# Gate products moved to the early heads of a sparse-attention stage

## The chip, the cores and the metric

One core of one Trainium2 chip runs the whole program. The metric is the device time of one launch in microseconds (us): the median of several runs. Beside it there is one profiled execution, from which all rows come.

## The reference, cut to what matters

The program computes two transformer-like blocks. The change lies in the second block, in the sparse attention over 1024 tokens (8 heads of 64, one shared key and value head) and in a projection that is worked on beside it:

```python
proj = h @ w_in[l]
u, q, k, v, qi, ki, wi, gates = jnp.split(proj, IN_SPLITS, axis=-1)   # gates: 2 * 1024 columns
...
iscore = jnp.where(visible[None], iscore, -jnp.inf)
_, idx = lax.top_k(iscore, k_sel)          # 256 keys of each query
logits = einsum('bhqk', q, k[idx]) * a_scale     # masked where invalid
o = softmax(logits) @ v[idx]
...
merged = sigmoid(g_ssm) * (y_ssm @ w_proj_ssm) + sigmoid(g_att) * (y_att @ w_proj_attn)
```

The gate columns `g_ssm` and `g_att` depend on `h` alone. They are needed only in the merge, after the attention.

## The kernel before, in words

The program is a row of stages, each with its own instruction streams for the five engines, which meet only through semaphores. The change is in `stage_sparse` (L2738), which runs from about 2466 to 2882 us of the span; the merge (`stage_merge`, L2973) follows it.

**Heads.** The stage treats eight tiles of 128 queries with 8 heads each: 64 steps, which the code and this text call heads 0 to 63. A tile `i` sees `(i+1)*128` keys. The order of the tiles is `turns` (L2761): 0, 1, 7, 6, 5, 4, 3, 2. So heads 0 to 7 have 128 keys, 8 to 15 have 256, 16 to 23 have 1024, 24 to 31 have 896, 32 to 39 have 768, 40 to 47 have 640, 48 to 55 have 512 and 56 to 63 have 384.

**TensorE, one head** (`values`, L2813): wait for the head's exponentials; transposes T of the probabilities (L2821), one for each 128 keys; the logits of the head two further on (L2797); a part of a gate product (L2809); wait for the copy of the transposes; the product with the values (L2831). Every eighth head an output is transposed too (L2839). Logits contract over 64 channels (64 rows of the array), and the products with the values are 64 columns wide.

**Gate products.** 26 of them (`gate_tasks`, L2769; six were done in an earlier stage). One is 8 products of 128x128 by 128x512, each of which is two instructions in the trace. Before, each head n below 52 carries half a product (L2825), k = 0 to 3 in even heads and 4 to 7 in odd heads, so that a line L2809 of a head stands for 8 instructions. All go into PSUM bank 7, so a product's first instruction waits until ScalarE has evicted the one before (L2807, L2874). SyncE stores each evicted product and then fetches a further weight slice of 512 KB into one of two buffers (L2777 to L2784).

**VectorE.** For each head it adds the mask to the logits and takes the maximum (`attend`, L2948 and L2950), which releases ScalarE's exponential (L2855). Between the heads it works through the choice of the 256 keys (`choose`, L2931): for each of three pairs of tiles (7 and 6, 5 and 4, 3 and 2) a search bit by bit, 32 units of two counting passes (L2897) each, and last the mask itself (`masked`, L2917). The units of pair g are spread over heads 16g to 16g+15, so the last two bit units and the mask come right after the attend of heads 15, 31 and 47, and the next attend is queued behind them.

**ScalarE, one turn n** (L2876): copy of the transposes of head n-1 (L2863), exponential of head n, and a gate eviction when one is due.

Of the kernel before, what the change touches and what calls it, by code (L numbers as in the profile page):

```python
# [30 lines left out]
HEADS, HD = 8, 64  # L31
# [2706 lines left out]
def stage_sparse(e):  # L2738
# [29 lines left out]
    s_gh, s_gw, s_gst = e.s_gh, e.s_gw, [e.sem(f"sp_gst{i}") for i in range(2)]  # L2768
    gate_tasks = [(c, n) for c in range(2 * KD) for n in range(2) if n or c >= SCAN_GATES]  # L2769
    GN = len(gate_tasks)  # L2770
    with nc.Block() as block:  # L2771
        @block.sync
        def _(sp):
            def load(c):
                at = 512 + RN + c * P
                sp.dma_start(wg[:, c % 2], w_in[:, :, at:at + P]).then_inc(s_gw[c % 2], 16)
            for q, (c, n) in enumerate(gate_tasks):  # L2777
                sp.wait_ge(s_gev, q + 1)
                sp.dma_start(e.gates_dram[c, :, n * 512:(n + 1) * 512], go[:, q % 2]).then_inc(s_gst[q % 2], 16)
                if n and c + 2 < 2 * KD:  # L2780
                    load(c + 2)
                if q in (GN // 2, GN // 2 + 4):
                    g = (q - GN // 2) // 4
                    sp.dma_start(e.w_proj[:, g], e.in_[("w_proj_ssm_2", "w_proj_attn_2")[g]][0].rearrange("(k p) n -> p k n", p=P)).then_inc(e.s_wproj[g], 16)  # L2784
            for i in range(2):
                sp.wait_ge(s_gst[i], 16 * GN // 2)

        @block.tensor
        def _(pe):
            def logits(n):  # L2790
                a, i, h = heads[n]
                hh = slice(64 * (h % 2), 64 * (h % 2) + 64)
                if n >= 2:
                    pe.wait_ge(s_pm, n - 1)
                for c in range(0, (i + 1) * P, 512):
                    w = min(512, (i + 1) * P - c)
                    ins = nc.tensor.matmul(ps[:, 2 * (n % 2) + c // 512, 0:w], e.hd[hh, h // 2, i * P:(i + 1) * P], e.hd[hh, KB, c:c + w], start=True, stop=True)  # L2797
                ins.then_inc(s_lg, 1)

            def gates(q, half):  # L2800
                c, n = gate_tasks[q]
                if q == 0 and half == 0:
                    pe.wait_ge(s_gh, 16)
                if half == 0 and (n == 0 or c < SCAN_GATES):
                    pe.wait_ge(s_gw[c % 2], 16 * (c // 2 + 1))
                if q and half == 0:
                    pe.wait_ge(s_gev, q)  # L2807
                for k in range(4 * half, 4 * half + 4):
                    ins = nc.tensor.matmul(ps[:, 7, :], wg[:, c % 2, k], hT[:, k, n * 512:(n + 1) * 512], start=(k == 0), stop=(k == KD - 1))  # L2809
                if half == 1:  # L2810
                    ins.then_inc(s_gmm, 1)

            def values(n):  # L2813
                a, i, h = heads[n]
                pe.wait_ge(s_ex, n + 1)
                if n >= 1:
                    pe.wait_ge(s_pT, n)
                if h >= 2 and a >= 1:
                    pe.wait_ge(s_o, a)
                for b in range(i + 1):  # L2820
                    ins = nc.tensor.transpose(ps[:, 4 + b // 4, (b % 4) * P:(b % 4 + 1) * P], pr[:, n % 2, b * P:(b + 1) * P], e.ident)  # L2821
                ins.then_inc(s_tr, 1)
                if n + 2 < len(heads):
                    logits(n + 2)
                if n // 2 < GN:  # L2825
                    gates(n // 2, n % 2)
                pe.wait_ge(s_pT, n + 1)
                if h == 0 and a >= 1:
                    pe.wait_ge(s_on, a)
                for b in range(i + 1):  # L2830
                    ins = nc.tensor.matmul(ps[:, 6, h * HD:(h + 1) * HD], pT[:, n % 2, b], e.rv[:, b, 0:HD], start=(b == 0), stop=(b == i))  # L2831
                ins.then_inc(s_pv, 1)

            def output(a, n):

                pe.wait_ge(s_on, a + 1)
                pe.wait_ge(s_pT, n)
                for k in range(4):
                    ins = nc.tensor.transpose(ps[:, 4, k * P:(k + 1) * P], on[:, a % 2, k * P:(k + 1) * P], e.ident)  # L2839
                ins.then_inc(s_ot, 1)  # L2840

            logits(0)
            logits(1)
            for n in range(len(heads)):
                values(n)
                if n > HEADS and n % HEADS == 1:
                    output(n // HEADS - 1, n + 1)
            output(TL - 1, len(heads))

        @block.scalar  # L2850
        def _(act):
            def softmax(n):
                a, i, h = heads[n]
                act.wait_ge(s_pm, n + 1)
                nc.scalar.activation(pr[:, n % 2, 0:(i + 1) * P], pr[:, n % 2, 0:(i + 1) * P], ACT.Exp, bias=sm[:, a % 2, 1, h:h + 1],  # L2855
                                     scale=HD ** -0.5, accum_out=sm[:, a % 2, 2, h:h + 1]).then_inc(s_ex, 1)

            def turned(n):
                a, i, h = heads[n]
                act.wait_ge(s_tr, n + 1)  # L2860
                if n >= 2:
                    act.wait_ge(s_pv, n - 1)
                nc.scalar.activation(pT[:, n % 2, 0:i + 1], ps[:, 4:6, :].rearrange("p a (b c) -> p (a b) c", c=P)[:, 0:i + 1], ACT.Copy).then_inc(s_pT, 1)  # L2863

            def output(a):
                act.wait_ge(s_ot, a + 1)
                i = turns[a]
                nc.scalar.activation(e.yaT[:, :, i * P:(i + 1) * P], ps[:, 4, :].rearrange("p (a b) -> p a b", b=P), ACT.Copy).then_inc(s_o, 1)

            def gates(q):  # L2870
                act.wait_ge(s_gmm, q + 1)
                if q >= 2:
                    act.wait_ge(s_gst[q % 2], 16 * (q // 2))
                nc.scalar.activation(go[:, q % 2], ps[:, 7, :], ACT.Copy).then_inc(s_gev, 1)  # L2874

            for n in range(len(heads) + 1):  # L2876
                if n >= 1:
                    turned(n - 1)
                if n < len(heads):
                    softmax(n)  # L2880
                if n >= 2 and n % 2 == 0 and n // 2 <= GN:
                    gates((n - 2) // 2)
                if n > HEADS and n % HEADS == 2:
                    output(n // HEADS - 1)
            output(TL - 1)
# [367 lines left out]
def stage_ffn_down(e):  # L3253
# [27 lines left out]
    with nc.Block() as block:  # L3281
# [72 lines left out]
        def _(dve):  # L3354
# [58 lines left out]
STAGES = [stage_entry, stage_da_project, stage_da, stage_gdn_project, stage_gdn, stage_gdn_out,  # L3413
          stage_out_router, stage_choose, stage_experts, stage_between, stage_project2,
          stage_ssm, stage_glu, stage_sparse,
          stage_merge, stage_out2, stage_ffn_up, stage_ffn_down]

# [57 lines left out]
```

## Time and profile before

| what | value |
|---|---|
| median of 3 runs | 3933.43 us (3932.34 to 3933.57) |
| the profiled execution | 3939.54 us |
| its span, first to last instruction | 3937.7 us |
| granted TensorE clock, mean over the span | 0.948 |
| PE busy | 3623.9 us (92%) |
| PEld busy | 1910.6 us (49%) |
| DVE busy | 1520.3 us (39%) |
| ACT busy | 759.4 us (19%) |
| POOL busy | 368.3 us (9%) |

PE is TensorE's matmul side, PEld its weight load, DVE is VectorE, ACT ScalarE, POOL GpSimd. The clock is given as a share of 2.4 GHz: 0.50 is 1.2 GHz. The engines' shares are averages over stages with different limits, so they say little about one stage; the rows below are from inside it. Start times are microseconds from the span's start. In a timeline row the second figure is the busy time of the merged instructions, the last matmul's modelled drain included; the distance between two starts is what a step really takes from its engine.

### The profile page before, as it was taken

To read this page: it belongs to the slowest core of one execution; us is meant where nothing else is said; L and a number is where in the kernel's file an instruction comes from. 1 tells how busy PE (TensorE), PEld (TensorE's weight loads), DVE (VectorE), ACT (ScalarE), POOL (GpSimd) and SP (SyncE) were. 2 spreads that over 40 slices of the span, in tenths; PEclk is the share of its full clock that TensorE was granted. 3 is DMA by queue.
4 is the path that set the end of the run, shared out by engine and by line. 5 is a ranking of instruction groups with operands and counts; after the bars stand their busy time and mean duration, and the time that the engine had idled before them with its cause. 6 is when DMAs were issued, how large, how long until landed. Compare 5 with 4: busy or idle time off the path is not lost. (4 is left out here: it accounts for less than half of the span.)

```text
span 3937.7 us, 32752 instructions
## 1 busy us (share of the span) xinstructions
PE 3623.9 (92%) x12692; PEld 1910.6 (49%) x12692; DVE 1520.3 (39%) x2703; ACT 759.4 (19%) x1408; POOL 368.3 (9%) x347
## 2 busy tenths in 40 slices
PE   7998999987889499999987999889999899999999
PEld 3445656544765344444433664345544444444444
DVE  3526662576333400001008563978521322222420
ACT  2004451442431000000002223223220111111000
POOL 0000000014620000000001020000000122221000
PEclk8999998988989699999988999889999999999999
DMA  6400000014332598888844032112132111110300
GB/s 241 142 9 23 1 1 14 30 58 120 87 124 96 176 347 311 316 318 322 309 154 186 0 64 83 51 30 75 33 112 96 43 43 43 43 50 30 144 22 32
DMA packets 200718, 431.22 MB, mean 110 GB/s; under 512 B 71561, under 2 KB 125993, under 8 KB 187761
## 3 DMA queue, kind: packets, MB, share of 16 engines
q1 hardware_dynamic: 191154, 397.85, 29.2%
q0 software_dynamic: 8272, 29.38, 2.5%
q8 instruction: 92, 1.51, 0.2%
q10 hardware_dynamic: 1152, 2.10, 0.1%
q14 instruction: 48, 0.39, 0.0%
HBM read 380.04 MB, written 48.07 MB: 109 GB/s over the span
## 5 line engine op out<-in xcount | busy, mean ns | idle before, releaser
L1820 PE MATMUL psum<-arena 128*128 128x512 f32 x1536 | 673.1, 596 | 5.5 <-DMA arena<-in_w_gate_dram 3.1
L3165 PE MATMUL psum<-arena 128*128 128x512 f32 x1232 | 531.5, 594 | 5.7 <-DVE arena L3223 4.1
L1820 PEld LDWEIGHTS psum<-arena 128*128 128x128 f32 x1536 | 290.4, 191 | 365.5 <-issue 362.5
L3165 PEld LDWEIGHTS psum<-arena 128*128 128x128 f32 x1232 | 234.4, 191 | 302.2 <-issue 294.5
L3319 PE MATMUL psum<-arena 128*128 128x512 f32 x528 | 228.6, 595 | 3.6 <-PEq L3138 3.6
L2809 PE MATMUL psum<-arena 128*128 128x512 f32 x416 | 201.7, 629 | 0.1
L742 PE MATMUL psum<-arena 128*128 128x512 f32 (+1 forms) x512 | 198.2, 543 | 1.1 <-PEq L456 1.1
L2897 DVE TENSOR_SCALAR_CACHE_REDUCE arena<-arena 128x1024 f32<-128x1024 f32 (+2 forms) x192 | 173.7, 943 | 1.9
L477 PE MATMUL psum<-arena 64*128 64x512 f32 (+1 forms) x384 | 156.1, 551 | 11.1 <-ACT arena L531 10.2
L3319 PEld LDWEIGHTS psum<-arena 128*128 128x128 f32 x528 | 100.3, 190 | 132.0 <-issue 131.8
L2113 PE MATMUL psum<-arena 128*128 128x512 f32 (+1 forms) x384 | 162.1, 582 | 0.0
L3234 DVE TENSOR_TENSOR arena<-arena,psum 128x512 f32<-128x512 f32 x44 | 30.3, 688 | 305.7 <-PE psum L3165 305.7
L742 PEld LDWEIGHTS psum<-arena 128*128 128x128 f32 x512 | 97.1, 191 | 96.3 <-issue 93.0
L1911 DVE SCALAR_TENSOR_TENSOR arena<-psum,arena 128x1024 f32<-128x1024 f32 x16 | 20.6, 1285 | 309.8 <-PE psum L1820 309.8
L3154 POOL TENSOR_TENSOR arena<-arena 128x512 f32<-128x512 f32 x22 | 28.7, 1304 | 1153.1 <-issue 783.3
L350 PE MATMUL psum<-arena 128*128 128x512 f32 (+1 forms) x320 | 127.8, 555 | 1.9 <-PEq L154 1.9
L2809 PEld LDWEIGHTS psum<-arena 128*128 128x128 f32 x416 | 77.9, 197 | 103.8 <-issue 102.3
L2113 PEld LDWEIGHTS psum<-arena 128*128 128x128 f32 x384 | 88.8, 233 | 68.5 <-issue 55.6
L1577 PE MATMUL psum<-arena 128*128 128x512 f32 x256 | 114.3, 607 | 1.8 <-PEq L1438 1.8
L1897 DVE TENSOR_TENSOR arena<-arena,psum 128x1024 f32<-128x1024 f32 x16 | 19.6, 1223 | 242.5 <-PE psum L1820 242.5
L3008 PE MATMUL psum<-arena 128*128 128x512 f32 x256 | 112.2, 601 | 0.9 <-PEq L2771 0.9
L3071 PE MATMUL psum<-arena 128*128 128x512 f32 x256 | 110.1, 592 | 2.4 <-PEq L2984 2.4
(514 smaller groups left out, 4674.2 us busy)
## 6 DMA issues: line engine op xcount, KB each, us to landing
arena<-in_w_gate_dram SPq DMA_DIRECT2D x32, 2048.0 KB, 7.4
arena<-in_w_up_dram SPq DMA_DIRECT2D x32, 2048.0 KB, 9.1
arena<-in_w_down_dram SPq DMA_DIRECT2D x32, 2048.0 KB, 8.0
arena<-in_w_mod_dram SPq DMA_DIRECT2D x12, 2048.0 KB, 9.5
arena<-gd_rows SPq DMA_DIRECT2D x56, 256.0 KB, 4.3
arena<-in_w_in_dram SPq DMA_DIRECT2D x22, 512.0 KB, 4.3
arena<-in_w_ffn_gate_dram SPq DMA_DIRECT2D x11, 1024.0 KB, 5.4
arena<-in_w_ffn_up_dram SPq DMA_DIRECT2D x11, 1024.0 KB, 5.4
```

The source lines that it names most:

```text
L350: ins = nc.tensor.matmul(e.ps[:, i % 4, 0:n], w[:, c % 2, k, m * P:(m + 1) * P], e.hT[:, k, s:s + n], start=(k == 0), stop=(k == KD - 1))
L477: ins = nc.tensor.matmul(ps[:, 3 * m + j, 0:n], e.qT[64 * m:64 * m + 64, h, t * P:(t + 1) * P], e.kT[64 * m:64 * m + 64, h, c:c + n], star ...
L742: ins = nc.tensor.matmul(e.ps[:, i % 4, 0:n], w[:, (m // 2) % 2, k, (m % 2) * P:(m % 2 + 1) * P], e.hT[:, k, s:s + n], start=(k == 0), sto ...
L1577: ins = nc.tensor.matmul(ps[:, 2 * (t % 2) + j, :], cat(k)[:, t * P:(t + 1) * P], w[:, k, j * 512:(j + 1) * 512], start=(k == 0), stop=(k ...
L1820: ins = nc.tensor.matmul(ps[:, banks + j, :], lhs[:, k], W[n][:, h, k % 4, j * 512:(j + 1) * 512], start=(k == 0), stop=(k == KD - 1))
L2113: ins = nc.tensor.matmul(ps[:, BANK(i), 0:n], lhs, w[:, (c + 2) % 3, k, 0:n], start=(k == 0), stop=(k == KD - 1))
L2809: ins = nc.tensor.matmul(ps[:, 7, :], wg[:, c % 2, k], hT[:, k, n * 512:(n + 1) * 512], start=(k == 0), stop=(k == KD - 1))
L2897: nc.vector.tensor_scalar((rank, equal)[j][:, 0:(i + 1) * P], B(i), bound[:, j:j + 1], 0.0, ALU.is_ge, ALU.add, accum_out=count[:, j:j + 1 ...
L3008: ins = nc.tensor.matmul(ps[:, 2 * (i % 4) + g, :], wp[:, g, k, m * P:(m + 1) * P], y[:, k, n * 512:(n + 1) * 512], start=(k == 0), stop=( ...
L3071: ins = nc.tensor.matmul(ps[:, 2 * (t % 4) + j, :], e.merged[:, k, t * P:(t + 1) * P], w[:, k, j * 512:(j + 1) * 512], start=(k == 0), sto ...
L3165: ins = nc.tensor.matmul(out(q), left[:, k], right[:, k], start=first and k == 0, stop=last and k == 3, skip_group_check=not first)
L3319: ins = nc.tensor.matmul(ps[:, bank + t, :], left(c)[:, tok(t)], right(c), start=first and c == 0, stop=c == KC - 1, skip_group_check=not ...
```

## The change

Heads 0 to 19 carry a whole gate product each (both halves), heads 20 to 31 half a product each, and heads 32 to 63 none. The same 26 products are computed in the same order, stored by the same transfers. ScalarE evicts a product in the turn after the head that completed it.

```diff
@@ -2768,6 +2768,9 @@
     gate_tasks = [(c, n) for c in range(2 * KD) for n in range(2) if n or c >= SCAN_GATES]
     GN = len(gate_tasks)
+    EARLY = 2 * HEADS + 4
+    halves = lambda n: ((n, 0), (n, 1)) if n < EARLY else (divmod(n + EARLY, 2),)
+    ready = lambda n: n if n < EARLY else (n + EARLY) // 2 if (n + EARLY) % 2 else None
@@ -2822,8 +2825,9 @@
                 if n + 2 < len(heads):
                     logits(n + 2)
-                if n // 2 < GN:
-                    gates(n // 2, n % 2)
+                for q, half in halves(n):
+                    if q < GN:
+                        gates(q, half)
                 pe.wait_ge(s_pT, n + 1)
@@ -2878,8 +2882,8 @@
                 if n < len(heads):
                     softmax(n)
-                if n >= 2 and n % 2 == 0 and n // 2 <= GN:
-                    gates((n - 2) // 2)
+                if n >= 1 and ready(n - 1) is not None and ready(n - 1) < GN:
+                    gates(ready(n - 1))
                 if n > HEADS and n % HEADS == 2:
```

## Rows read from the trace of the kernel before

**Rows 1.** Timeline of PE, heads 0, 1, 3, 11 and 12, 14 and 15
```profile
2475.01 0.33 PE L2831 MATMUL psum<-arena 128*128 128x64 f32 x2
...
2475.79 3.70 PE L2809 MATMUL psum<-arena 128*128 128x512 f32 x8
2479.33 0.33 PE L2831 MATMUL psum<-arena 128*128 128x64 f32 x2
...
2486.31 0.33 PE L2821 MATMUL psum<-arena 128*128 128x128 f32 x1 [1.43 <-ACT arena L2855]
...
2541.92 0.55 PE L2831 MATMUL psum<-arena 128*128 128x64 f32 x4
...
2543.26 3.70 PE L2809 MATMUL psum<-arena 128*128 128x512 f32 x8
...
2560.05 0.55 PE L2831 MATMUL psum<-arena 128*128 128x64 f32 x4
...
2562.67 3.70 PE L2809 MATMUL psum<-arena 128*128 128x512 f32 x8
```

**Rows 2.** Timeline of DVE, attends of heads 15 and 16
```profile
2559.03 0.42 DVE L2948 CUSTOM_DVE_ANT_0 arena<-psum,arena 128x256 f32<-128x256 f32 x1
...
2580.08 1.22 DVE L2948 CUSTOM_DVE_ANT_0 arena<-psum,arena 128x1024 f32<-128x1024 f32 x1
```

**Rows 3.** Timeline of PE, starts of heads 16, 19 and 20
```profile
2582.82 1.97 PE L2821 MATMUL psum<-arena 128*128 128x128 f32 x8 [16.06 <-ACT arena L2855]
...
2613.71 1.04 PE L2821 MATMUL psum<-arena 128*128 128x128 f32 x8
...
2621.87 1.04 PE L2821 MATMUL psum<-arena 128*128 128x128 f32 x8
```

**Rows 4.** Groups by line in the stage: gate evictions on ACT
```profile
L2874 ACT ACTIVATE arena<-psum 128x512 f32<-128x512 f32 x26 | 15.4, 594 | 49.9 <-PE psum L2809 49.7
```

**Rows 5.** DMA issues of the stage's first 64 us, KB, us to landing
```profile
arena<-in_w_in_dram SPq DMA_DIRECT2D x4, 512.0 KB, 4.3
```

**Rows 6.** Timeline of PE: starts of heads 32 and 48, head 63's values
```profile
2716.32 0.87 PE L2821 MATMUL psum<-arena 128*128 128x128 f32 x6
...
2826.97 0.61 PE L2821 MATMUL psum<-arena 128*128 128x128 f32 x4
...
2878.62 0.88 PE L2831 MATMUL psum<-arena 128*128 128x64 f32 x6 [0.58 <-ACT arena L2863]
```

**Rows 7.** Timeline of DVE, attends of heads 33, 34, 41, 42, 47, 48
```profile
2720.70 0.96 DVE L2948 CUSTOM_DVE_ANT_0 arena<-psum,arena 128x768 f32<-128x768 f32 x1
...
2725.21 0.96 DVE L2948 CUSTOM_DVE_ANT_0 arena<-psum,arena 128x768 f32<-128x768 f32 x1
...
2778.16 0.82 DVE L2948 CUSTOM_DVE_ANT_0 arena<-psum,arena 128x640 f32<-128x640 f32 x1
...
2782.53 0.82 DVE L2948 CUSTOM_DVE_ANT_0 arena<-psum,arena 128x640 f32<-128x640 f32 x1
...
2809.98 0.83 DVE L2948 CUSTOM_DVE_ANT_0 arena<-psum,arena 128x640 f32<-128x640 f32 x1 [2.18 <-PE psum L2797]
...
2822.90 0.69 DVE L2948 CUSTOM_DVE_ANT_0 arena<-psum,arena 128x512 f32<-128x512 f32 x1
```

**Rows 8.** Stretches: length, PE busy (instructions), granted clock, DMA share, GB/s
```profile
2487.30:2490.60 3.30, 3.30 (x5) 0.50 0.00 0
...
2582.80:2588.40 5.60, 5.58 (x12) 0.50 0.52 140
2588.40:2592.80 4.40, 4.40 (x6) 0.50 0.00 0
...
2853.00:2876.00 23.00, 21.95 (x125) 1.00 0.03 12
614.60:619.60 5.00, 5.00 (x47) 1.00 0.00 2
621.00:643.00 22.00, 22.00 (x104) 0.50 0.00 1
```

## The prediction

> **What bounds the kernel now.** The page's shares (PE 92% of the span) say only that PE is the engine to watch, so I went on to the stage itself: first the timeline of PE head by head, then that of DVE, then the granted clock by stretches.
>
> Heads 0 to 15 are bound by DVE. Its two bit units and an attend take 5.9 to 6.1 us a head, while PE has some 4.4 to 4.9 us of work and stands idle before most transposes, 1.43 us in the row shown [rows 1]. After head 15's attend the last units and the mask of the first pair are queued on DVE, so head 16's attend starts 21.05 us later [rows 2] and PE waits 16.06 us for it [rows 3].
>
> From head 16 to the end PE is bound by its own work: transposes follow the values of the head before with no idle but the copies of an output. The stage has 162.3 us from head 32's transposes to head 63's values [rows 6].
>
> The clock matters as much. It is 0.50 after PE's idle times, even a short one within the first heads, and after the 16 us [rows 8]. From 2582.8 PE is busy without a gap, on transposes, logits (64 rows of the array) and then gate products, and the clock stays at 0.50 for 5.6 us of the first two and 4.4 us of the third; then it is full. Elsewhere 22 us of unbroken 128x16 matmuls run at 0.50 [rows 8]. Heads without gates kept a full clock, but with PE 95% busy and after a stretch at full [rows 8].
>
> **Part 1, heads 0 to 15 (slower).** Half a product is 3.54 us of PE (2475.79 to 2479.33), a whole one 7.08. Between two heads' gate products lie 0.78 us with one key block, 1.34 with two, and 2.62 once the logits are 1024 wide (heads 14 and 15) [rows 1]. Head 0 gets 3.54 more, so head 1's gate product starts at 2479.3. From there: 14 products x 7.08 = 99.1, six gaps of 0.78 = 4.7, six of 1.34 = 8.0, two of 2.62 = 5.2, one output with its copy, estimated at 1.4 from four transposes and a copy of the size of [rows 4]. A product also has to wait until ScalarE has evicted the one before, 0.594 us [rows 4], against a gap of 0.78: I take 0.1 for each of 8 heads, 0.8 (bounds 0 and 0.6 a head, 20 heads: 12 us). Head 15's product then starts at 2598.5, and PE is ready for head 16 after 7.08 + 0.39, at 2606.0.
>
> DVE, now with time to spare, is no longer the later one: head 15's logits stand before head 13's product, at 2579.1, and today it is 23.8 us from that attend (2559.03) to head 16's transposes (2582.82), which gives 2602.9 [rows 2, 3]. So the wait of 16.06 us is gone, and still head 16 starts 2606.0 - 2582.8 = **23.2 us later**: PE's new work there, 16 x 3.54 = 56.6, is more than twice the idle time that it fills.
>
> Weight slices: in products 2 to 5 one is fetched after each eviction and is wanted one product later. From the end of a product that leaves 7.08 + 2 x 0.8, and eviction, two issues and the landing of 4.3 us [rows 5] take about 6 of these 8.7 us. Taken at 0; up to 5 us in all if landings double.
>
> **Part 2, heads 16 to 19 (slower).** Four more halves, 14.2 us. PE comes to head 16 without the idle, so its clock is full: today the transposes of head 16 take 1.97 us for 1.04, and the head 13.2 (with its logits and products) where head 19, the same size, takes 8.16 [rows 3]. That is 5.0 back. **+9.2.** Heads 20 to 31 keep their half each: 0, since PE alone bounds them today and its work there is unchanged. Sum so far **+32.4**.
>
> **Part 3, heads 32 to 63 (the doubtful one).** Twenty halves leave: 70.8 us of PE. The naive sum would be 32.4 - 70.8 = -38, and it fails twice.
>
> First, DVE. Its cadence with two bit units is 4.51 us a head for 768 keys, 4.37 for 640, and 12.92 for head 47 with the mask behind it [rows 7]. PE without gates needs (110.65 - 16 x 3.54) / 16 = 3.4 us a head at full clock [rows 6]. So DVE would bound heads 32 to 47: head 33's attend starts at 2720.70 on today's clock, its transposes 2.4 us later, but PE is through with head 32 at about 2719.7 and idles 3.4 us. Then 7 x 4.51 + 7 x 4.37 + 0.9 (an output's scaling) + 12.92, less 0.6 since a 512-wide exponential comes sooner: 75.4, and with the 6.8 of head 32, 82.2 in place of 110.65: -28.5 at most.
>
> Second, the clock. PE idle for 3.4 us right at head 33, and about 1 us a head after it, is more than what took it to 0.50 in the first heads [rows 1, 8]. What is left in these heads is transposes, 64-row logits and 64-column products. Those are the kinds that did not bring it back in 5.6 us at head 16; only the gate products did, and these are gone. I take it that the clock falls at head 33 and stays at 0.50 to the merge. The factor on PE's work: transposes 1.97/1.04 = 1.89, and for narrow matmuls bound by their weight loads (47/5.0)/(104/22.0) = 1.99 [rows 3, 8]; I take 1.94 for all. Work from head 32 to 63: 162.3 - 70.8 = 91.5, of which head 32 (3.4) is at full clock and some 4 us are waits for ScalarE that don't scale: 84.1 x 1.94 = 163.2, plus 3.4, plus the idle 3.4, plus 4.0. At 0.50 PE needs 6.6 us a head where DVE needs 4.5, so DVE is hidden again, but for the mask after head 47: 12.92 + 1.8 against 12.8 of PE work, 1.9. Sum 175.9, less about 1 for the part of head 33 still at full clock: 174.9 in place of 162.3, **+12.6**. The end of the stage and the merge begin at 0.50 today as well: 0.
>
> **Sum.** 23.2 + 9.2 + 12.6 = **+45.0 us**. The profiled execution (3939.5, span 3937.7) would give 3984.5; it lies 6.1 above the median, and from the median the forecast is 3933.4 + 45.0 = **3978.4**. With 1.89 or 1.99 it moves by 4.2 either way, the eviction term by up to +11, the fall of the clock some heads later by -2 a head: 3966 to 3990 for this case.
>
> One rule speaks against part 3. The Trainium skill, page "TensorE: Matmul & The Clock Gate", section "Part 1: The HAM clock gate", has it that idle is the throttled state and sustained matmul activity releases it, without a word there on the kind of matmul. By that rule the unbroken work of heads 33 on would itself lift the clock, and the result would be that of the third rival. The stretches of 5.6 and 22 us [rows 8] disagree with it as far as it is meant for any busy PE.
>
> **Rivals.**
> 1. *The clock holds through heads 32 to 47 and falls at the mask.* PE then idles about 10 us before head 48 as it did before head 16, and the last 16 heads run at 0.50: (2878.62 - 2826.97) - 14.2 = 37.5, of which 34.8 scale: 70.2 in place of 51.7, +18.6. Sum 32.4 - 28.5 + 18.6 = +22.5, **3956**. For it: short idle times in the first heads did not lower the clock each time. Against it: the idle at head 33 is twice as long as those. 8%.
> 2. *Gate products that don't follow each other so fast:* the single bank, or a late slice, makes each of the 20 wait. Up to +17 on top, **3990 to 3995**. Against it: today the gap of the same size shows no wait beyond that for the exponential. 4%.
> 3. *The other side: the clock is full wherever PE has work,* so heads 32 to 47 run at DVE's cadence and heads 48 to 51 lose their four halves at full rate: 32.4 - 28.5 - 14.2 = -10.3, **3923**. For it: heads 52 to 62 of today [rows 8]. It decides against my forecast if less than about 11 us of PE's own work in heads 33 to 63, 84 in all, is done at 0.50. 10%.
> 4. *The clock comes and goes:* anything from 3926 to 3965. 3%.
>
> **Numbers.** 75% for the forecast. The range for 8 in 10, 3948 to 3990, takes in rival 1 and leaves out rival 3. A difference under 0.2% (8 us) can't be told from none: faster 10% (rival 3), the same 3%, slower 87%.
>
> **What would show it.** Right: head 16's transposes 23 us later and with no wait of tens of us before them; the clock at full from about 2474 to head 32; then 0.50 from head 33 to the stage's end, with PE busy and DVE waiting for logits; T to T 6.6 us in heads 34 to 39 and 4.9 in 50 to 55. Wrong: a clock of 1.00 in heads 34 to 63 (part 3 falls, rival 3), or waits before L2809 (part 1 too small).

## The result, and the profile after

The changed kernel takes **3979.52 us** in the median (3975.66 to 3986.48, 5 runs), the kernel before 3933.57 (3932.34 to 3938.04, 5 runs) beside it: ratio **1.0116**, 95% interval 1.0102 to 1.0130. The forecast was 3978.4. The kernel before ran again in each set of the experiments, with medians of 3937.51, 3936.56 and 3937.09 us (25, 7 and 13 runs). So times of different sets can be set side by side to about 4 us only, and the distance of 46.0 between the two kernels may be some 3 or 4 us too large. The ratios are each taken against the kernel before of the same set.

First the profile's page: its span line, the busy line of PE, and the granted clock in 40 slices of 99.4 us. It was 3937.7 us and 3623.9 us of PE before.

```profile
span 3976.1 us, 32752 instructions
PE 3682.1 (93%) x12692; PEld 1954.6 (49%) x12692; DVE 1520.8 (38%) x2703; ACT 757.9 (19%) x1408; POOL 368.4 (9%) x347
...
PEclk8999998988889699999988999998579999999999
```

The same 12692 matmuls keep PE busy for 58 us more, which is slower work and not more of it. The 5 and the 7 in the clock (slices 29 and 30, 2783 to 2982 us) say where.

The stage's two ends, as PE's timeline has them (start, busy time, engine, line, operation, tiles, count, idle time before and what ended it); the kernel before:

```profile
2466.05 0.80 PE L2797 MATMUL psum<-arena 64*128 64x128 f32 x4 [4.58 <-PEq L2644]
...
2882.41 62.84 PE L3008 MATMUL psum<-arena 128*128 128x512 f32 x141 [0.94 <-PEq L2771]
```

and the changed one:

```profile
2460.71 0.80 PE L2800 MATMUL psum<-arena 64*128 64x128 f32 x4 [4.58 <-PEq L2644]
...
2918.50 26.72 PE L3012 MATMUL psum<-arena 128*128 128x512 f32 x55 [0.94 <-PEq L2774]
```

The stage has grown from 416.4 to 457.8 us, **+41.4**. Ahead of it this execution is 5.3 us shorter, in stages that the change does not touch, and behind it 2.3 longer; 41.4 - 5.3 + 2.3 = 38.4, the difference of the spans. The medians differ by 46.0, since the profiled execution of before lay 6.0 above that kernel's median of these runs, and that of the changed kernel (3977.98) 1.5 below its own.

The heads inside the stage: lines are shifted (logits L2800, gate products L2812, transposes T L2824, values L2835). The first three are head 1's product and values and head 2's product; then head 16's T, the T of heads 32 and 33, 35 and 36, 48, and 51 and 52, with head 63's values last. They answer to [rows 1, 3, 6].

```profile
2473.36 7.11 PE L2812 MATMUL psum<-arena 128*128 128x512 f32 x16
2480.30 0.33 PE L2835 MATMUL psum<-arena 128*128 128x64 f32 x2
...
2481.25 3.24 PE L2812 MATMUL psum<-arena 128*128 128x512 f32 x7
...
2598.39 1.04 PE L2824 MATMUL psum<-arena 128*128 128x128 f32 x8
...
2740.64 0.88 PE L2824 MATMUL psum<-arena 128*128 128x128 f32 x6
...
2747.28 1.54 PE L2824 MATMUL psum<-arena 128*128 128x128 f32 x6 [2.80 <-ACT arena L2859]
...
2762.99 1.49 PE L2824 MATMUL psum<-arena 128*128 128x128 f32 x6
...
2769.87 1.49 PE L2824 MATMUL psum<-arena 128*128 128x128 f32 x6
...
2846.75 1.11 PE L2824 MATMUL psum<-arena 128*128 128x128 f32 x4 [1.73 <-ACT arena L2859]
...
2867.69 1.06 PE L2824 MATMUL psum<-arena 128*128 128x128 f32 x4
...
2872.45 1.06 PE L2824 MATMUL psum<-arena 128*128 128x128 f32 x4
...
2914.04 1.54 PE L2835 MATMUL psum<-arena 128*128 128x64 f32 x6 [0.58 <-ACT arena L2867]
```

Head 16 has lost its wait of 16.06 us and starts later all the same. But for the 0.78 us that each copied output costs, PE's next wait is at head 33, 2.80 us, for an exponential (L2859) that itself waits for DVE's maximum. DVE begins that maximum only here:

```profile
2745.01 0.96 DVE L2952 CUSTOM_DVE_ANT_0 arena<-psum,arena 128x768 f32<-128x768 f32 x1
```

From there to the end PE has hardly an idle time, and every head takes nearly twice as long as at full clock.

The stretches of PE say the same (from:to, length, PE busy and instructions, granted clock, DMA share, GB/s), and answer to [rows 8]:

```profile
2598.00:2740.00 142.00, 140.32 (x593) 1.00 0.15 49
2740.00:2750.00 10.00, 7.20 (x37) 0.84 0.08 29
2760.00:2900.00 140.00, 135.57 (x433) 0.50 0.00 0
```

The clock falls around the one wait at head 33 and stays at 0.50 while PE is 97% busy. The waits from 2740 to 2918 us (who waits for what: us in total, times, longest) show who is late there:

```profile
ACT arena L2867 <- PE psum L2824: 98.9, 32, 5.2
DVE arena L2952 <- PE psum L2800: 60.9, 22, 5.7
```

Both other engines now wait for PE. In the first heads of the kernel before it was PE that waited.

### The profile page after: what moved, and what is told of

Same layout as the page of the kernel before. It is cut to its first block and busy times, and to the rows that moved or that the text cites. A ratio compares the mean times of both kernels' runs of the same rounds, so it can differ in the third digit from the quotient of the medians.

```text
span 3976.1 us, 32752 instructions
## 1 busy us (share of the span) xinstructions
PE 3682.1 (93%) x12692; PEld 1954.6 (49%) x12692; DVE 1520.8 (38%) x2703; ACT 757.9 (19%) x1408; POOL 368.4 (9%) x347
## 5 line engine op out<-in xcount | busy, mean ns | idle before, releaser
L1820 PEld LDWEIGHTS psum<-arena 128*128 128x128 f32 x1536 | 289.3, 190 | 364.9 <-issue 361.9
L3169 PEld LDWEIGHTS psum<-arena 128*128 128x128 f32 x1232 | 234.7, 191 | 302.8 <-issue 294.6
L2812 PE MATMUL psum<-arena 128*128 128x512 f32 x416 | 188.4, 603 | 0.4
L477 PE MATMUL psum<-arena 64*128 64x512 f32 (+1 forms) x384 | 156.1, 550 | 11.1 <-ACT arena L531 10.2
L3323 PEld LDWEIGHTS psum<-arena 128*128 128x128 f32 x528 | 99.7, 189 | 130.9 <-issue 130.6
L742 PEld LDWEIGHTS psum<-arena 128*128 128x128 f32 x512 | 97.1, 191 | 96.3 <-issue 93.0
L2812 PEld LDWEIGHTS psum<-arena 128*128 128x128 f32 x416 | 76.6, 190 | 100.5 <-issue 100.2
L2113 PEld LDWEIGHTS psum<-arena 128*128 128x128 f32 x384 | 89.0, 234 | 68.9 <-issue 55.9
L2835 PEld LDWEIGHTS psum<-arena 128*128 128x128 f32 x576 | 99.7, 257 | 43.3 <-issue 32.8
```

Source lines behind the costliest of these rows:

```text
L477: ins = nc.tensor.matmul(ps[:, 3 * m + j, 0:n], e.qT[64 * m:64 * m + 64, h, t * P:(t + 1) * P], e.kT[64 * m:64 * m + 64, h, c:c + n], star ...
L742: ins = nc.tensor.matmul(e.ps[:, i % 4, 0:n], w[:, (m // 2) % 2, k, (m % 2) * P:(m % 2 + 1) * P], e.hT[:, k, s:s + n], start=(k == 0), sto ...
L1820: ins = nc.tensor.matmul(ps[:, banks + j, :], lhs[:, k], W[n][:, h, k % 4, j * 512:(j + 1) * 512], start=(k == 0), stop=(k == KD - 1))
L2113: ins = nc.tensor.matmul(ps[:, BANK(i), 0:n], lhs, w[:, (c + 2) % 3, k, 0:n], start=(k == 0), stop=(k == KD - 1))
L3169: ins = nc.tensor.matmul(out(q), left[:, k], right[:, k], start=first and k == 0, stop=last and k == 3, skip_group_check=not first)
L3323: ins = nc.tensor.matmul(ps[:, bank + t, :], left(c)[:, tok(t)], right(c), start=first and c == 0, stop=c == KC - 1, skip_group_check=not ...
```

## The experiments

The expectations called theory, clock theory or my reading follow the prediction: a wait takes the clock down, and the heads without gate products don't bring it up again. The edits of drop10, early13, spread and spread2 stand against the kernel before, all others against the changed kernel. Each is cut to the lines that decide, and the lines that fit the other engines and the semaphores to them are left out. In a table `sizes` each number is the count of steps in one head, from head 0 on; a step is one product of 128x128 by 128x512, 8 steps a gate product.

**1. Part 3 alone (drop10).** The kernel before, with nothing added in front; it leaves ten of the 26 products out of the result:

```diff
-                if n // 2 < GN:
+                if n // 2 < 16:
                     gates(n // 2, n % 2)
```

> The kernel before, without the gate products of heads 32 to 51 (ten products, 70.8 us of PE at full clock; they are left out, their stores and the weights still to be read are kept or left out with no effect on PE). Up to head 31 it is the kernel before. Clock theory: PE idles at head 33, the clock falls to 0.50 there and stays to the stage's end, so heads 32 to 63 take the 173 us of the changed kernel in place of 162: about +11, 3945 us, with a tenth of the stage's work gone. Rival (full clock, DVE's cadence in heads 32 to 47): -28.5 - 14.2 = -43, 3891 us.

Measured: 3948.05 us (3943.38 to 3955.69, 10 runs), ratio 1.0027 (1.0017 to 1.0036). Ten products less, 20 x 3.54 = 71 us of PE's work by [rows 1], and the kernel is no faster. Its timeline at heads 32 and 33, and its stretches:

```profile
2709.91 0.88 PE L2821 MATMUL psum<-arena 128*128 128x128 f32 x6
...
2716.55 1.54 PE L2821 MATMUL psum<-arena 128*128 128x128 f32 x6 [2.80 <-ACT arena L2855]
```

```profile
2720.00:2886.00 166.00, 158.75 (x509) 0.50 0.04 15
```

The same wait of 2.80 us at the same head, and the same clock after it. From head 32's transposes to the merge it has 177.8 us (2709.91 to 2887.73), the changed kernel 177.9 (2740.64 to 2918.50). So part 3 is there without part 1, and no part of it comes from the early heads. Rival 3 of the prediction (full clock wherever PE has work), at 3891, is out.

**2. Less in front (early13).** 13 products in heads 0 to 15 in place of 16, then half a product in each of heads 16 to 41:

```diff
+    sizes = [8, 4, 4] * 3 + [8] * 7 + [4] * 26      # steps of 128x512 in each head
```

> Whole products in heads 0, 3, 6 and 9 to 15, halves in the other heads up to 41, none from 42. The early part then fits under DVE: three products less than in the changed kernel are 3 x 6.96 = 20.9 off its 137.7 from the stage's start to head 16, 116.8 as before, with no idle of 16 us and so a full clock at head 16 (-5). Heads 42 to 47: DVE's 4.37 us against 3.0 of PE; clock theory: falls between head 43 and the mask at 47/48, heads 48 to 63 at 0.50: +7 to +12 against before. Sum +2 to +7, 3936 to 3941 us. Rival (full clock to the end): -5 and ten halves less but DVE's pace to head 48: about -25, 3908 us.

Measured: 3946.82 us (3940.03 to 3950.56, 8 runs), ratio 1.0024 (1.0013 to 1.0034). The early part does get cheaper: head 16 starts 120.7 us into the stage (2457.97 to 2578.68) without a wait, where 116.8 were expected. The clock falls in the late part, but later. The first wait of the late heads, 1.07 us, comes at head 46 (2793.12), and the clock of 1.00 ends within 3 us of it; head 48, and the clock:

```profile
2810.17 1.11 PE L2828 MATMUL psum<-arena 128*128 128x128 f32 x4 [7.03 <-ACT arena L2862]
```

```profile
2798.00:2884.00 86.00, 74.45 (x227) 0.50 0.01 4
```

The fall lies where I had it, between head 43 and the mask. The size was off: +9.3 us against the kernel before of the same set (3937.51), where I expected +2 to +7. Head 16 was 3.9 later than taken, and I had not reckoned with 7 us of waiting for the mask before head 48. The trace is of the fastest of the eight runs (3940.03); its stage is 7.6 us longer than that of before.

This trace has a longer wait too, and the clock did not fall after it. It is 2.66 us before the transposes of head 9 (2516.49), and the granted clock is 1.00 in every microsecond from 2510 to 2524.

**3. The same work spread (spread).** 13 products in heads 0 to 15, the other 13 in pieces of two to four steps over heads 16 to 57:

```diff
+    sizes = [8, 4, 4] * 3 + [8] * 7 + [2] * 8 + [3, 3, 2] + [4] * 6 + [2] * 12 + [4, 4] + [3, 3, 2] + [2] * 8
```

> As early13 up to head 15; then 2 to 4 steps (of 8 to a product) in every head to 55, more of them where DVE's masks delay heads 32 and 48, so that PE never idles. Same 26 products. Head 16 at 116.8 us of the stage as before, then PE's own work at full clock: heads 16 to 31 142.3 - 36 steps x 0.885 = 110.4, heads 32 to 63 91.5 + 60 x 0.885 = 144.6, in place of 133.5 + 162.3: -41 against before, 3893 us (3888 to 3905). Rival: heads with so little gate work lose the clock all the same: 1.94 times PE's work in part of heads 16 to 63, slower than before (over 3950).

Measured: 3913.59 us (3906.00 to 3916.29, 5 runs), ratio **0.9934** (0.9920 to 0.9947): faster than both kernels, but 17 us short of what was expected, 23.9 us below the kernel before beside it in place of 41. Three waits of PE left in it each took the clock down for some microseconds: 2.72 us before head 9 (2521.29), 1.69 before head 17 (2593.45) and 1.38 before head 41 (2754.41). A fourth, of 0.98 us at head 24, did not. The stretches around the three:

```profile
2520.00:2530.00 10.00, 8.71 (x18) 0.83 0.29 79
2590.00:2600.00 10.00, 8.31 (x31) 0.71 0.01 2
2750.00:2760.00 10.00, 8.62 (x27) 0.73 0.07 26
```

The four waits are 6.8 us. The clock of these three stretches and the 10 us behind two of them (0.95 and 0.93) comes to an estimated 8.5 us more, so together they are most of the 17.

**4. The waits moved (spread2).** More steps where DVE's cadence had left the waits, the last of them in head 49:

```diff
+    sizes = [8, 4, 4, 8, 8, 4, 4, 8, 8, 8, 4, 4, 8, 8, 8, 8] + [6, 2] + [2] * 4 + [2, 3, 3] + [3, 3, 2] + [4] * 4 + [2] * 4 + [2, 3, 3] + [4, 4] + [3, 3, 2] + [4] * 6
```

> The spread kernel with its four places of PE idle filled: 13 products in heads 0 to 15 in an order closer to DVE's pace (no idle of 2.7 us at head 8), six steps at head 16, more steps at heads 24, 39 and 40, the last product in head 49 and not 55. Same 26 products. If each idle and the stretch at 0.50 behind it is what the first version lost (its stage was 393.6 us in place of the 376 expected), 8 to 15 us come back: 3898 to 3908, some 35 below before. Rival (the losses were chance, or other waits take their place): as the first version, 0.993 of before.

Measured: 3905.03 us (3901.93 to 3912.15, 4 runs), ratio **0.9911** (0.9895 to 0.9928). It is the best version of the study that does the whole work: 31.5 us below the kernel before beside it (3936.56), with the stage at 387.7 us (2466.00 to 2853.73) in its trace, which is of the slowest of the four runs (3912.15). Of its waits one still takes the clock down, 3.17 us at head 16 with 7 us at the low clock behind it:

```profile
2587.06 1.97 PE L2828 MATMUL psum<-arena 128*128 128x128 f32 x8 [3.17 <-ACT arena L2862]
```

```profile
2587.00:2594.00 7.00, 6.94 (x14) 0.50 0.11 40
```

Shorter ones are left at heads 24 (0.98 us), 32 and 33, with the clock at 1.00 behind them, and heads 50 to 63, without any gate product, keep 1.00 too.

**5. The wait taken away (light_dve).** PE's instructions are those of the changed kernel. DVE's search and ranking for the last pair of tiles are left out (the mask there is only cleared, so the results of heads 48 to 63 are not those of the program), so that the maxima of heads 32 to 47 are never late:

```diff
+                if g == 2:
+                    if u == 32:
+                        for i in pairs[g]:
+                            nc.vector.tensor_scalar(B(i), B(i), 0.0, 0.0, ALU.mult, ALU.add).then_inc(s_bias, 1)
+                    return
```

> The changed kernel without the choice of keys of the last pair of tiles: its bit search and its ranking are left out, and DVE only clears that mask. PE's instructions are those of the changed kernel, none of the gate work in heads 32 to 63 is back. Theory (the clock falls because PE waits for DVE at head 33 and is only kept down by the kind of work): PE never idles from head 32, the clock stays full, heads 32 to 63 take 91.5 us in place of 173: -82 against the changed kernel, 3897 us. Rival (heads without 128x512 products can't hold the clock, whoever waits): little changes, 3970 or more.

Measured: 3896.63 us (3894.77 to 3902.69, 4 runs), ratio 0.9896 (0.9878 to 0.9914). Heads 32 and 33, 63, and the clock:

```profile
2739.79 0.87 PE L2824 MATMUL psum<-arena 128*128 128x128 f32 x6
...
2743.47 0.82 PE L2824 MATMUL psum<-arena 128*128 128x128 f32 x6
...
2833.60 0.88 PE L2835 MATMUL psum<-arena 128*128 128x64 f32 x6 [0.58 <-ACT arena L2867]
```

```profile
2740.00:2830.00 90.00, 86.59 (x512) 1.00 0.01 4
```

The same PE work, head 32's transposes to head 63's values, takes 93.8 us here and 173.4 in the changed kernel. This is the experiment that settles the cause. The heads without gate products don't lower the clock by themselves: they hold it at 1.00 for 90 us. Without the wait for DVE it does not fall, and once it is low they don't raise it again. One rival this run leaves open, that DVE's load, and not its lateness, keeps the clock down; burst34 below answers it, with 26 us of the same heads at 1.00 while the search runs. DVE's lateness costs 79.6 us in all; an estimate from the prediction's sums (3978 against rival 3's 3923) puts some 55 of these on the clock, and the rest on DVE's cadence at full clock.

**6. Work to stretch the heads (filler38).** 38 steps of 128x512 that nobody reads, in heads 32 to 47, so that PE is as late there as DVE. The table names the steps of each head:

```diff
+    extra = {32: 4, **{n: 2 for n in range(33, 45)}, 45: 4, 46: 3, 47: 3}
```

> The changed kernel with work added: in heads 32 to 47, 38 steps of a gate product (76 instructions of 128x512) whose results nobody reads, 33.6 us of PE at full clock. Clock theory: PE no longer idles at head 33 or at the mask after head 47, the clock stays full to head 63: heads 32 to 63 take 91.5 + 33.6 = 125 in place of 173 us: about -48 against the changed kernel, 3931 us. Rival (the low clock has another cause than PE's idle times): the work is added at 0.50, +65, 4044 us.

Measured: 3938.90 us (3926.88 to 3968.77, 10 runs), ratio 1.0014 (0.9990 to 1.0038). A median says little here, since the runs lie in two groups: six from 3926.88 to 3939.26 and four from 3955.81 to 3968.77. Extra work made the changed kernel faster in each of the ten, by 11 to 53 us. The trace (3964.47 us) is of the longer group. The next experiment gives a trace of the shorter one.

**7. The same kernel again (filler38_again).**

> The kernel with 38 unread steps in heads 32 to 47 once more, for a second trace: its ten runs were 3927 to 3939 six times and 3956 to 3969 four times, and the trace was of the longer group, with the clock falling after PE's idle of 0.70 us at head 48. My reading: in a run of the shorter group the same waits stand at heads 45 to 48, and the clock does not fall at head 48 but later or not at all, so that the last 15 heads take some 38 us in place of 67. Rival: the two groups part somewhere else, before this stage or at its first heads, and the stretch from head 48 on is the same in both.

Measured: 3934.13 us (8 runs: seven from 3930.19 to 3937.77, one at 3965.43); the trace, 3933.26 us, is of the shorter group. The longer trace at heads 41 and 48, with its clock:

```profile
2795.58 0.77 PE L2825 MATMUL psum<-arena 128*128 128x128 f32 x5 [1.38 <-ACT arena L2865]
...
2797.55 1.99 PE L2836 MATMUL psum<-arena 128*128 128x512 f32 x4
...
2834.50 0.66 PE L2825 MATMUL psum<-arena 128*128 128x128 f32 x4 [0.70 <-ACT arena L2865]
```

```profile
2790.00:2800.00 10.00, 8.62 (x38) 1.00 0.00 0
```

and the shorter one at the same places:

```profile
2792.91 0.76 PE L2825 MATMUL psum<-arena 128*128 128x128 f32 x5 [1.38 <-ACT arena L2865]
...
2794.88 3.58 PE L2836 MATMUL psum<-arena 128*128 128x512 f32 x4
...
2832.68 0.61 PE L2825 MATMUL psum<-arena 128*128 128x128 f32 x4
```

```profile
2790.00:2800.00 10.00, 8.62 (x39) 0.83 0.00 0
```

Both wait 1.38 us at head 41. In the shorter run this lowers the clock for a moment (0.83 over these 10 us), the filler steps there take 3.58 us for 1.99, and at the end of the head the clock is full again (1.00 from 2799). PE is then 1.6 us later, so it finds head 48's exponentials ready and does not wait there. In the longer run the clock stays up at head 41, PE comes early to head 48, waits 0.70 us there, and the clock falls some 2 us later (1.00 to 2836, 0.50 from 2837), where no wide step follows: from head 48's transposes to the merge 69.9 us (2834.50 to 2904.40) against 41.4 (2832.68 to 2874.11). That is 28.5 of the 31.2 us between the two. My expectation had the waits the same in both; they are not. On one trace of each group, my reading is that the fall that came early in the shorter run is what saved it; that the other runs part in the same way is not shown. What decides whether an idle of 1.38 us lowers the clock these traces don't show either. Its length alone does not: 2.66 us left the clock at 1.00 in early13, and 2.72 us before the same head lowered it in spread.

**8 and 9. A burst late and a burst early (burst50, burst34).** One whole product that nobody reads, in head 50 as here, or in head 34:

```diff
+                if 50 <= n <= 50:
+                    if n == 50:
+                        pe.wait_ge(s_gev, GN)
+                    for k in range(8):
+                        nc.tensor.matmul(ps[:, 7, :], wg[:, 0, k], hT[:, k, 0:512], start=(k == 0), stop=(k == 8 - 1))
```

> The changed kernel with one whole product of filler (16 instructions of 128x512, never read) in head 50. Theory: it lifts the clock, and since PE alone bounds heads 50 to 63 nothing takes it down again: it costs about 10 us itself and saves 23 (heads 51 to 63 take 28 us in place of 51): -13 against the changed kernel, 3966 us. Rival (the clock is held low through the stage, or falls back at once without such work): +10 to +14, 3990 us.

Measured: 3963.25 us (3959.92 to 3972.37, 4 runs), ratio 1.0066 (1.0045 to 1.0088): 16.3 us faster than the changed kernel, for 9 us of work more. The burst and the clock:

```profile
2862.74 9.09 PE L2835 MATMUL psum<-arena 128*128 128x512 f32 x16
```

```profile
2760.00:2862.00 102.00, 98.36 (x316) 0.50 0.00 1
2862.00:2866.00 4.00, 4.00 (x5) 0.50 0.00 0
...
2872.00:2901.00 29.00, 27.19 (x158) 1.00 0.00 1
```

102 us of the heads' own work at 0.50, then one product, in which the clock rises (1.00 from 2867 on), and the same kinds of work at 1.00 to the end of the stretch.

> The same burst in head 34, where DVE's pace (4.5 us a head) is slower than PE's work at full clock (3.5). Theory: the clock rises, PE catches up with DVE within two or three heads, idles, and the clock falls again by head 38 or so: 10 us of cost, 6 to 8 back: +2 to +5 against the changed kernel, 3982 us, with 0.50 from about head 38 to the end. Rival (once up it stays up, as in burst50): heads 35 to 47 at DVE's 4.5 us in place of 6.3, -10 or more, 3965 us.

Measured: 3965.28 us (3963.42 to 3970.07, 4 runs), ratio 1.0065 (1.0049 to 1.0082). The number is the rival's, the mechanism is not. Head 41's T, and the clock:

```profile
2794.86 1.33 PE L2824 MATMUL psum<-arena 128*128 128x128 f32 x5 [2.39 <-ACT arena L2864]
```

```profile
2766.00:2792.00 26.00, 25.51 (x148) 1.00 0.00 1
...
2800.00:2900.00 100.00, 95.91 (x299) 0.50 0.00 1
```

The clock is up after the burst, PE runs at 3.4 to 3.6 us a head, catches up with DVE (4.4 to 4.5 us a head [rows 7]), waits 2.39 us at head 41, and the clock is gone again for the rest of the stage. The cycle is as I had it, but I had the fall by head 38. DVE had gained a larger lead while PE was slow and in its burst, and PE needed six heads (35 to 40) to use it up. Three more heads at full clock, 3.3 us each, are 10 of the 17 us between my number and the measured one; the other 7 are not traced, and up to 4 of them may be the difference between the sets. Here the burst bought as many quick heads as DVE was ahead.

**10 and 11. The same burst in other forms (burst50_half, burst50_narrow).** Head 50 again, eight steps that contract over 64 rows, or 32 steps of 64 columns:

```diff
+                if n == 50:
...
+                    for k in range(8):
+                        nc.tensor.matmul(ps[:, 7, :], wg[0:64, 0, k], hT[0:64, k, 0:512], start=(k == 0), stop=(k == 7))
```

```diff
+                if n == 50:
...
+                    for k in range(32):
+                        nc.tensor.matmul(ps[:, 7, 0:64], wg[:, 0, k % 8], hT[:, k % 8, 0:64], start=(k == 0), stop=(k == 31))
```

> The changed kernel with 8 more steps in head 50, as in the burst of a whole unread product there (3963 us), but each step contracts over 64 rows in place of 128 (64x512). In the changed kernel two such instructions take 2.00 us from start to start at a clock of 0.50, so 16 of them 16.0. My reading of the prediction (64-row steps are among the kinds that do not bring the clock back): the clock stays at 0.50 through the burst and to the stage's end, and the time is 3979.5 + 16.0 = 3995 (3990 to 4000). Rival (any unbroken wide stream brings it back, the rows used don't matter): full clock within some 4 us of the burst's start, as with 128 rows, and 3963 to 3968.

> The changed kernel with 32 unread steps of 128 rows and 64 columns in head 50, the form of the products with the values: 64 instructions at 1.76/8 = 0.22 us at a clock of 0.50, 14.1 us. My reading: the clock stays at 0.50 to the stage's end, and the time is 3979.5 + 14.1 = 3993.6 (3988 to 3998). Rival (an unbroken stream on all 128 rows brings it back whatever its width): full clock within the burst, 3962 to 3968.

Measured: 3993.43 us (3988.68 to 3996.79, 4 runs), ratio 1.0145 (1.0129 to 1.0162), and 3992.40 us (3990.17 to 3998.48, 4 runs), ratio 1.0138 (1.0121 to 1.0155). Each costs its own time and gives nothing back. The last 10 us of the burst with what follows, over 64 rows (16 instructions from 2857.83 on, 13.8 us):

```profile
2862.00:2880.00 18.00, 18.00 (x39) 0.50 0.00 0
2880.00:2920.00 40.00, 39.22 (x121) 0.50 0.00 1
```

and of 64 columns (64 instructions from 2867.90 on, 13.7 us), the burst's end and what follows:

```profile
2877.00:2930.00 53.00, 52.22 (x170) 0.50 0.00 0
```

Some 14 us without a gap, longer than the burst of 128x512, and the clock stays where it is. In the prediction this was read off 5.6 and 22 us of before [rows 8]; here it is tested in the same place against a burst that does work. The third kind of work in these heads, the transposes, has no burst of its own.

## Why the prediction was right

**Part 1, heads 0 to 15: 23.2 predicted, 20.9 measured** (from the stage's start to head 16's transposes 116.8 us before, 137.7 after). As forecast, the wait of 16 us is gone, PE is the later one, and no idle time stands before head 16. The term that was too large is the whole product, taken as twice 3.54: a whole product takes 6.94 to 6.97 (2473.36 to 2480.30, 2537.21 to 2544.18), which over 14 products is 1.7. The wait for the eviction is 0.17 in head 2 (2480.30 to 2481.25, 0.95 for 0.78; the eviction itself runs from 2480.50 to 2481.10) where I took 0.1. The weight slices cost nothing, as taken: no wait of L2812 for a transfer stands among the stage's groups. Head 1's product starts 2.9 us later instead of 3.5, which gives the other 0.6.

**Part 2, heads 16 to 31: 9.2 predicted, 8.75 measured** (133.5 to 142.25 us from T to T). Four halves more, and the full clock at head 16: its transposes take 1.04 us again [rows 3].

**Part 3, heads 32 to 63: 12.6 predicted, 11.1 measured** (162.3 to 173.4 us). Each link held: DVE late at head 33, a wait of 2.80 us (3.4 predicted), the clock at 0.50 from then on, 6.88 us a head in heads 35 on (6.6) and 4.76 in heads 51 on (4.9), and 1.73 us of waiting for the mask (1.9). Taken apart as in the prediction, the 173.4 are 3.8 of head 32, waits of 2.8, 1.7 and 0.4, 4.3 of the idle time around copies by ScalarE (four of 0.78 and two of 0.58), and 160.4 of PE's scaled work, where I had 163.2. In light_dve the same work is 85.6 (93.8 less 3.7, 0.3 and 4.3). So the base of 84.1 was 1.5 small, the factor of 1.94 was large (160.4 by 85.6 is 1.87), and the two errors cancel in part.

**The end of the stage: 0 predicted, 0.7 measured** (values of head 63 to the merge, 3.8 and 4.5 us).

So 45.0 were forecast and 41.4 stand in the stage; the medians differ by 46.0. Of these 46.0 the traces carry the 41.4, and 2.3 in later stages that the change does not touch. The 5.3 us that the changed kernel's trace gains ahead of the stage go the other way. The rest is the place of the two profiled executions among their runs, and by the later sets of the kernel before the 46.0 is itself 3 or 4 us too large. The mechanism and the size of each part were right; that the totals, 3978.4 and 3979.5, lie 1.1 apart is luck.

**The rule that spoke against part 3.** In the changed kernel PE is 97% busy for 140 us at 0.50, and light_dve has the same work at 1.00. The Trainium skill, page "TensorE: Matmul & The Clock Gate", section "Part 1: The HAM clock gate", has sustained matmul activity release the throttle. For the burst of 128x512 the trace agrees (0.50 to 2866, 1.00 from 2872); for the heads' own work and for the two bursts of other forms it does not, and the measurement decides.

**What the prediction said too broadly.** It counted the transposes among the kinds that did not bring the clock back, on 5.6 us in which they ran together with 64-row logits. An earlier stage of before has transposes alone, at a clock of 0.50 when they start; the clock is 0.54 from 2092 to 2095 and 1.00 from 2095 to 2098, after the last of them:

```profile
2091.31 3.62 PE L2042 MATMUL psum<-arena 128*128 128x128 f32 x16 [1.69 <-DVE arena L2023]
```

So what holds for these heads is that their mix, and 64-row or 64-column steps by themselves, did not bring it back; for transposes by themselves it does not hold. And the 22 us of 128x16 matmuls are not only a kind that stays low. They are part of one row without idle time that begins at 1.00 (614.6 to 619.6, [rows 8]) and goes over to 0.50 within it, at 620 to 621:

```profile
614.58 29.03 PE L714 MATMUL psum<-arena 128*128 128x16 f32 x160
```

There no wait of PE took the clock down. That the heads' mix holds a full clock, which part 3 relied on when it blamed the wait, rested on 23 us of before [rows 8]; light_dve showed it afterwards.

**The rivals.** Rival 1 (the clock falls at the mask only) would be 3956: the changed kernel waits at head 33 first. It is what early13 and the longer filler38 trace come near to. Rival 3 had its test in drop10. Its observation, heads without gates at full clock in before, was sound. It fails on the wait; without the wait, in light_dve, what it says of the clock is so.

**What I mis-sized later.** Against the kernel before of the same set, early13 was 2 to 7 us slower than I expected and spread 17. In early13 that is a later head 16 and the wait for the mask, in spread the waits that were left and the time at the low clock behind three of them.

## What to carry to other kernels

Work moved off an engine's busy stretch is not time won: ask first which engine is next (here DVE, 4.5 us a head against PE's 3.6) and what PE's waiting does to its clock, since here a wait of 2.8 us was followed by 170 us of PE at half its clock. Give PE independent wide work in pieces just large enough that it never waits for the slower engine, and keep some of it for the places behind the waits that can't be removed; spread2, with the same 26 products, is 31.5 us faster than before by that alone. Where a stage runs at 0.50 with PE busy, look at the timeline where the clock falls: here it was the last wait ahead of the stretch, and in the 128x16 matmuls of [rows 8] it was the work itself.

## What the runs showed of the hardware

**The granted clock has a history.** The same matmuls of heads 33 to 63 ran at 1.00 (light_dve, no wait ahead of them) or at 0.50 (changed kernel, a wait of 2.80 us ahead of them), and at 0.50 no stretch of theirs brought it back, in 140 us with PE 97% busy; a product of 128x512 steps did, in both places where it was tried (burst50, burst34).

**More work, less time.** One unread product took 16 us off the changed kernel (burst50), 38 unread steps 11 to 53 (filler38).

**Short waits are a toss.** The same idle of 1.38 us at the same head lowered the clock in one execution of filler38 and not in another, and the one where it fell was the faster by 31 us. Nor does the length sort them: 0.70 us was followed by a fall (filler38, head 48), 2.66 us was not (early13, head 9). The runs of filler38 lie in two groups some 30 us apart, and a single profile shows only one of them.
